# The pooled branch's four running sums on GpSimd, between its masks, instead of on VectorE

**Trace summary.** How to read it: one execution, slowest core, us unless ns; L and a number is a source line. 1 busy time by engine, 2 the same in 40 slices (tenths; PEclk the granted TensorE clock), 3 DMA queues, 4 the chain that set the end, 5 groups by cost and what they waited for, 6 DMA issues and landing times.

```text
span 3703.4 us, 50210 instructions
## 1 busy us (share of the span) xinstructions
PE 3689.0 (100%) x16718; PEld 3046.1 (82%) x16718; DVE 2572.4 (69%) x4016; ACT 1341.3 (36%) x1804; POOL 1774.6 (48%) x1251
## 2 busy tenths in 40 slices
PE   9999999999999999999999999999999999999999
PEld 7888888888888888888877888888888888888887
DVE  8854658888563388788788546588875634888776
ACT  5543333333332333323454433333333323333333
POOL 2200100788887187766222001008888862876671
PEclk9999999999999999999999999999999999999999
DMA  5433323566666699999345323246666667999992
GB/s 192 169 123 101 105 83 136 144 146 142 163 173 171 237 367 379 350 353 348 133 141 181 119 99 106 80 145 145 145 145 159 179 162 259 370 375 356 351 340 98
DMA packets 348876, 738.21 MB, mean 199 GB/s; under 512 B 105424, under 2 KB 171344, under 8 KB 347472
## 3 DMA queue, kind: packets, MB, share of 16 engines
q1 hardware_dynamic: 105696, 380.68, 29.4%
q10 hardware_dynamic: 124272, 221.36, 16.9%
q0 software_dynamic: 118784, 134.68, 15.6%
HBM read 650.33 MB, written 119.80 MB: 208 GB/s over the span
## 4 chain that ended last, share of the span: by engine, by line
PE 98%; DVE 1%; ACT 0%; issue 0%; DMA 0%; POOL 0%; SPq 0%; DVEq 0%; POOLq 0%; ACTq 0%
PE banks L1493 65%; PE banks L1768 28%; PE banks L1604 1%; PE banks L1745 1%; PE banks L1697 1%; PE banks L1595 1%; PE banks L1618 0%; DVE xl L950 0%; PE banks L1517 0%; DVE hT L1415 0%; PE banks L1699 0%; DVE rs_mix L943 0%; DMA raw<-in_stream 0%; DVE lo L938 0%; PE banks L1608 0%
## 5 line engine op out<-in xcount | busy, mean ns | idle before, releaser
L938 DVE TENSOR_TENSOR lo<-raw,hi 128x1024 fp32r<-128x1024 f32 x719 | 881.0, 1227 | 715.0 <-ACT hi L542 708.9
L1493 PE MATMUL banks<-xh,hi 128*128 128x512 f32 x3272 | 1279.9, 391 | 3.8 <-DVE xl L950 3.5
L1493 PE MATMUL banks<-xl,hi 128*128 128x512 f32 x3272 | 1272.3, 389 | 0.0
L1493 PE MATMUL banks<-xh,lo 128*128 128x512 f32 x3272 | 1271.7, 389 | 0.0
L481 POOL DMA_INDIRECT gate_table<-scat_g,scat_at x512 | 892.8, 1744 | 589.0 <-issue 557.3
L542 ACT ACTIVATE hi<-raw 128x1024 fp32r<-128x1024 f32 x719 | 731.7, 1042 | 170.1 <-DMA raw<-in_stream 127.7
L1493 PEld LDWEIGHTS banks<-xh,hi 128*128 128x128 f32 x3272 | 614.6, 188 | 138.0 <-issue 8.1
L1493 PEld LDWEIGHTS banks<-xh,lo 128*128 128x128 f32 x3272 | 614.1, 188 | 128.2
L1493 PEld LDWEIGHTS banks<-xl,hi 128*128 128x128 f32 x3272 | 614.7, 188 | 124.0 <-issue 1.7
L753 ACT ACTIVATE eo<-banks 128x512 f32<-128x512 f32 x256 | 153.2, 599 | 965.5 <-PE banks L1493 965.5
L1768 PE MATMUL banks<-lo,ah 128*128 128x512 f32 x1536 | 472.9, 389 | 0.0
(11 more groups left out here) (257 smaller groups left out, 3049.3 us busy)
## 6 DMA issues: line engine op xcount, KB each, us to landing
raw<-in_stream SPq DMA_DIRECT2D x719, 512.0 KB, 3.5
early<-eo ACTq DMA_DIRECT2D x256, 256.0 KB, 2.0
eb<-early ACTq DMA_DIRECT2D x64, 768.0 KB, 12.6
gate_table<-in_stream ACTq DMA_DIRECT2D x16, 2048.0 KB, 9.2
gb<-gate_table ACTq DMA_DIRECT2D x64, 512.0 KB, 6.4
hot_table<-stage ACTq DMA_DIRECT2D x8, 2048.0 KB, 8.0
gt<-hot_table ACTq DMA_DIRECT2D x64, 256.0 KB, 9.5
gate_table<-scat_g,scat_at POOLq DMA_INDIRECT x512, 3.6
```

The lines of the kernel that those rows point to most:

```text
L938: dve.tensor_tensor(lo[k % RING][:, 0:w], raw[k % RAW][:, 0:w], hi[k % RING][:, 0:w].bitcast(f32), ALU.subtract).then_inc(lo_split, 1)
L1493: ins = pe.matmul(out_ap, st[slot][:, a:a + P], mv, start=first and i == 0, stop=last and i == 2)
```

**Starting point.**

| what | value |
|---|---|
| time, median of 3 runs | 3706.14 us (3705.88 to 3706.24) |
| profiled execution: its time, its span | 3705.18 us, 3703.4 us |
| granted TensorE clock | 1.0 |
| TensorE (PE) busy | 3689.0 us, 100% of the span |
| VectorE (DVE) busy | 2572.4 us, 69% |
| ScalarE (ACT) busy | 1341.3 us, 36% |
| GpSimd (POOL) busy | 1774.6 us, 48% |
| chain that ended last | PE 98%, DVE 1%, the rest below 1% |
| running sums, L1046 | 32 of 691 ns (median) |
| waits of TensorE, in all | 3.5 us for DVE `xl`, 3.4 us at the start for POOL `negtri`, 3.2 us for POOL `sql` |

**Task.**

```python
# attention, for each head
log_beta = jax.nn.log_sigmoid(z)
log_stay = jnp.where(mask, jax.nn.log_sigmoid(-z), 0.0)
log_remain = lax.cumsum(log_stay, axis=3, reverse=True) - log_stay
w = jnp.where(mask, jnp.exp(log_beta + log_remain), 0.0)
...
# pooling, for each group gi with window win of (2, 4, 8, 16)
pooled = (cs - shifted) / count[None, :, None] - ug      # cs: running sum over tokens
outs.append(jnp.einsum('bsc,cd->bsd', pooled.astype(u.dtype), pool_w[gi]))
```

**Modification.** GpSimd makes the running sums. After it has masked head 0's softplus it waits for the projected group and makes the first three; after head 1's masks it makes the fourth. Each add waits for the one before it on a new semaphore. VectorE waits for the fourth in place of making any.

```diff
-DVE_PAIR, DVE_TURN = 14, 2
+DVE_PAIR, DVE_TURN = 10, 2
...
+        windows = sem("windows")
...
                             keep_later(attS[h], s, sp_masked[h])
+                        if h == 0:
+                            pool.wait_ge(dve_evac, 4 + l * V_ALL + b * 8 + 4)
+                        for w in range(GROUPS - 1) if h == 0 else range(GROUPS - 1, GROUPS):
+                            if w:
+                                pool.wait_ge(windows, (l * PAIRS + b) * GROUPS + w)
+                            pool.tensor_tensor(pw[:, w + 1, 16:], pw[:, w, 16:], pw[:, w, 16 - (1 << w):16 + SEQ - (1 << w)],
+                                               ALU.add).then_inc(windows, 1)
...
                     def pool_tokens():
 
-                        taken(4)
-                        for w in range(GROUPS):
-                            link(dve.tensor_tensor(pw[:, w + 1, 16:], pw[:, w, 16:], pw[:, w, 16 - (1 << w):16 + SEQ - (1 << w)],
-                                                   ALU.add))
+                        dve.wait_ge(windows, (s1 + 1) * GROUPS)
                         total = pw[:, bass.ds(b + 1, 1), :].rearrange("p a t -> p (a t)")
```

**Outcome.** The kernel now needs 0.84% more time.

| | time, median | against before |
|---|---|---|
| before | 3706.14 us | |
| changed | 3736.75 us (3736.63 to 3738.77, 3 runs) | ratio 1.0084 [1.0071, 1.0098] |

The account below looks back on a forecast made before the run. The prediction took TensorE to bound the kernel where the change acts. A new TensorE stall of about 1.6 us a pair, 13 us over eight pairs, gave 3706 + 13 = 3719 us, range 3704 to 3731.

Parts of the forecast that it names:

- TensorE bounds the kernel, and VectorE's four adds are off its path: Four-pair loops: TensorE has 100% of the span; removing four VectorE adds, 2.87 us a pair, shortens nothing TensorE waits for.
- Three adds take GpSimd about 3.9 us and the fourth 1.3: GpSimd between both heads' masks: three adds, about 3.9 us, just fit its idle 4.35 us; the fourth takes 1.3 us.
- The first three adds hold up VectorE's work on two SBUF operands: In GpSimd's gap, VectorE's head 0 low parts (1.69 us) and weight split (1.22 us) slow as an overlapped split did.
- the 2 to 3.4 us forecast: VectorE's softplus of head 1, the masks behind it and head 1's low parts come some 2 to 3.4 us later.
- The slack is 1.25 us: Head 1's first low part is out near 105.45 us, TensorE takes it at 106.70: about 1.25 us to spare.
- So TensorE stalls about 1.6 us a pair, 13 us in all: TensorE waiting for head 1's low parts: a new stall of about 1.6 us a pair, 13 us over eight pairs.
- Nothing was put in for the clock: The forecast sum, 3706 + 13 us, holds only TensorE's stall and no term for its granted clock.
- The other side: the slack swallows the overlap: Rival: the overlap costs VectorE under 1.2 us a pair, the slack absorbs it, time stays 3706 us; chance of same 0.40.

**Why the prediction named the right cause and less than half of its price.**

The change made the kernel slower by 30.6 us (3736.75 against 3706.14). The main cause: GpSimd's running sums read SBUF while VectorE makes the low parts of the softplus from two operands in SBUF, and a low part that starts inside an add ends only after it. The low parts of head 0 took 4.23 us in place of 1.69, those of head 1 2.95, so TensorE waited once in each of the eight pairs of heads, 17.0 us in all, and behind six of the eight waits its granted clock fell from 2.4 to 1.2 GHz. With fills that read nothing, and last a little longer, in the place of the adds, the kernel took 3705.84 us, against 3705.78 before.

- *TensorE bounds the kernel, and VectorE's four adds are off its path.* Right. With VectorE relieved and nothing held up the time was 3705.84 against 3705.78 us.
- *Three adds take GpSimd about 3.9 us and the fourth 1.3.* Right: 3.80 and 1.33 us. GpSimd was not late with its masks: it had been idle for 3.12 us when head 1's softplus came.
- *The first three adds hold up VectorE's work on two SBUF operands, read from one weight split of 2.02 us in place of 1.22.* Right in kind. They took head 0's low parts alone, by 2.54 us; the split ran after the adds, in 1.21 us. The delay lay in the 2 to 3.4 us forecast.
- *The slack is 1.25 us.* Right but for 0.07. Before, TensorE took the first low part of head 1 1.38 us after it was out; in the changed kernel it took it 0.06 us after, so 1.32 us could be used up. The forecast took a quarter of 1.69 us for that part, but it is the smallest of the four and took 0.28 us.
- *So TensorE stalls about 1.6 us a pair, 13 us in all.* This step failed: the term was too small. For the three adds by themselves it was nearly right: with these on GpSimd and the fourth back on VectorE, TensorE stood idle for 1.06 us a pair, a pair took 1.44 us longer, and the kernel lost 11.4 us. But the fourth add was priced only as GpSimd's own time, though it stands beside head 1's low parts, where the slack is already gone: the first of them took 1.36 us in place of 0.28, and the wait grew to 2.13 us. A pair with this wait takes 2.61 us longer. Of the rest, 0.15 us is the end of the last product ahead of the wait, which no next product overlaps any more, and 0.33 us comes from the sums behind the wait, which now also follow the second and third low part at 0.06 us (2.99 us in place of 2.66 up to the next projection; as long with the wait filled). That makes 8 x 2.61 = 20.9 us where 13 were forecast.
- *Nothing was put in for the clock.* This term was missing. With TensorE's wait filled by products that serve nothing, the low parts were as late as ever, the clock stayed at full speed, and the kernel took 3727.10 us: 9.65 us less. The wait without the clock, 21.3 us, would have lain inside the forecast range, which ended at 3731 us.
- *The other side: the slack swallows the overlap.* It did not. Even selects of one input and 0.72 us each, put where the adds stand, cost 4.6 us (3710.45).

The Trainium skill, page "SBUF — State Buffer", section "Who interferes with whom", says that a VectorE instruction with two inputs in SBUF contends with a GpSimd instruction that reads SBUF, not with one that only writes. The traces agree: head 0's low parts took 4.23 us beside adds, 2.94 beside selects, 1.69 beside fills. The Trainium skill, page "SBUF — State Buffer", section "SBUF: two separate sides", says that the one which starts first keeps the shared ports for its whole length. The trace agrees: low parts that start inside an add end 0.15 to 0.54 us after it, and the one that starts 0.01 us ahead of an add keeps its 0.41 us.

The 1.3 us by which the changed kernel's opening was longer in the profiled execution go with a lower granted clock there, 0.89 over the first 30 us against 1.00. The program is the same there. With three adds on GpSimd the opening was 1.7 us longer at 0.89, and with selects in their place, with fills, or with TensorE's wait filled it was 0.3 to 0.7 us longer at 0.94. These are single executions, and why the clock was lower in them stays open.

**What to carry to other kernels.**

Before work goes to GpSimd, look at what VectorE runs beside its new place. Here its instructions with two operands in SBUF that started inside a GpSimd instruction reading SBUF were held up until after it (0.84 us lost to each add of 1.10 to 1.30 us), though VectorE was busy for only 69% and GpSimd for 48% of the span. So price the collision of each moved instruction, the last one too, against the slack of the chain it delays. Where the bound engine is TensorE, a new wait can cost more than its length: here 2.13 us of idle time made a pair 2.61 us longer, and 4.17 where the granted clock fell behind it. Relief of an engine that nothing waits for was worth nothing here: with it alone the time was 3705.84 against 3705.78 us, inside an interval of 0.1%.

**What the runs showed that was not expected.**

The hold-up does not need two operands on GpSimd: one is enough. The loss goes with how long GpSimd reads, as far as two kinds of instruction show it (1.25 us lost to 2.20 us of selects, 2.54 to 3.80 us of adds).

A short wait can cost the clock, and not always. Behind idle times of 2.13 us it fell to 1.2 GHz in six pairs and stayed in two; behind 1.06 us it stayed in all eight. Why it stayed in those two is not shown. The fall comes with a lag: in the second pair TensorE ran again from 112.86 us, and the stretch from 114 to 116 us had 0.50. The Trainium skill, page "TensorE: Matmul & The Clock Gate", section "What's actually happening", says that the clock is gated by how busy TensorE has lately been and knows a full and a half rate; here the filled wait at 1.00 and the empty one at 0.50 agree.
